# Signalling the first norm's rows, token blocks and filter table one by one, and moving two splits of a weight unit

### What does this kernel compute?

```python
h = layer_norm(x, ln0_g, ln0_b)
for i in range(DEPTH):                       # DEPTH = 2
    u = h @ w_in[i]                          # 1024 x 2560
    y_hy = hyena_mixer(u[..., :o_q], ...)    # its filters: sin(freq1*(z @ fw1 + fb1)), ..., (hdn @ fw3) * window
    ...
    h = layer_norm(DN_ALPHA * h + mix, ln1_g[i], ln1_b[i])
    y_moe = hier_moe(h, ...)
    ...
    h = layer_norm(DN_ALPHA * h + y_moe + y_ple, ln2_g[i], ln2_b[i])
```

### What was edited?

The four spread rows get a signal each, and TensorE's order becomes rows (first half) gain and bias, row (second half) gain, first transposes, row (second half) bias. Each token block of x has its own signal, so statistics of block 0 start when it has landed. The window table gets its own signal and is waited for where it is used. In the first norm VectorE computes half of the first unit's residue ahead of the turned banks and half behind them. At the end of layer one both engines split layer two's first unit ahead of the evacuated sum, and the `norm_and_turn` that follows has no split.

```diff
-        params_in = {n: signal(f"{n}_in", 16) for n in ("hy", "filt", "cols", ...)}
-        x_in = signal("x_in", 16)
+        params_in = {n: signal(f"{n}_in", 16) for n in ("hy", "filt", "win", "cols", ...)}
+        x_in = [signal(f"x_in{tb}", 16) for tb in range(TB)]
...
-                param("filt", L, WIN[:, :, :], A["c_win"])
+                param("win", L, WIN[:, :, :], A["c_win"])
...
# TensorE
-            for half in range(2):
-                for slot in range(2):
-                    ins = pe.matmul(BK[2 * half + slot][:, :], ONES[0:1, :], ROW[0:1, slot, 512 * half:512 * half + 512],
-                                    start=True, stop=True)
-            ins.then_inc(*small_ready.tick("ln0_rows"))
+            def first_row(half, slot):
+                pe.matmul(BK[2 * half + slot][:, :], ONES[0:1, :], ROW[0:1, slot, 512 * half:512 * half + 512],
+                          start=True, stop=True).then_inc(*small_ready.tick(("ln0_row", half, slot)))
+            first_row(0, 0)
+            first_row(0, 1)
...
+                if L == 0:
+                    first_row(1, 0)
                 turn(("h", L), X, DC, [dve_ready.at(("h_a", L))], groups=(0, 1), banks=(4, 5, 4, 5))
+                if L == 0:
+                    first_row(1, 1)
...
# ScalarE, end of the experts
-                elif L == 2:
+                elif L != 3:
                     split(FIRST_WIDTH[L])
                 for half in range(2):
                     if half == 0:
                         act.wait_ge(*small_ready.at(("down", L)))
                     else:
-                        act.wait_ge(unit_used, s.count(-1 if L in (1, 2) else 0))
+                        act.wait_ge(unit_used, s.count(-1 if L < 3 else 0))
                     act.activation(YH[:, half * 512:half * 512 + 512], BK[4 + half][:, :], ACT.Copy)\
                        .then_inc(*evac_a.tick(("yh", L, half)))
...
-                elif L != 2:
+                elif L == 3:
                     split(FIRST_WIDTH[L])
...
# VectorE, end of the experts
-                elif L == 2:
+                elif L != 3:
                     split(FIRST_WIDTH[L])
...
# VectorE, head
-            dve.wait_ge(*x_in.at("x"))
-            measure(X)
+            for tb in range(TB):
+                dve.wait_ge(*x_in[tb].at("x"))
+                for half in range(2):
+                    go(dve.bn_stats(NST[:, 2 * tb + half, :], X[:, tb, 512 * half:512 * half + 512]))
+            gather_stats()
+
+            def first_norm():
+                do(dve.tensor_scalar(RS[:, 0:TB], MV[:, 0:TB, 1], LN_EPS, None, ALU.add))
+                variance("ln0")
+                dve.wait_ge(*small_ready.at(("ln0_row", 0, 0)))
+                shift(X, 0, row_in_bank)
+                rooted("ln0", TB)
+                dve.wait_ge(*small_ready.at(("ln0_row", 0, 1)))
+                scale(X, 0, row_in_bank)
+                done(("h_a", 0))
+                dve.wait_ge(*small_ready.at(("ln0_row", 1, 0)))
+                shift(X, 1, row_in_bank)
+                split_part(0)
+                turn(("h", 0), DC, TH, TL, banks=(4, 5, 4, 5), groups=(0, 1))
+                split_part(1)
+                s.unit += 1
+                sync()
+                dve.wait_ge(*small_ready.at(("ln0_row", 1, 1)))
+                scale(X, 1, row_in_bank)
+                done(("h_b", 0))
...
                 if L == 0:
-                    norm_and_turn("ln0", small_ready.at("ln0_rows"), ("h_a", 0), ("h_b", 0), ("h", 0), row=row_in_bank)
+                    first_norm()
...
                 def window():
                     dve.wait_ge(*small_ready.at(("f3", L)))
+                    dve.wait_ge(*params_in["win"].at(L))
...
                 if L < DEPTH - 1:
-                    norm_and_turn(("ln2", L), rows_in.at(("ln2", L)), ("h_a", L + 1), ("h_b", L + 1), ("h", L + 1))
+                    norm_and_turn(("ln2", L), rows_in.at(("ln2", L)), ("h_a", L + 1), ("h_b", L + 1), ("h", L + 1),
+                                  then_split=False)
```

More of the change, by code:

```diff
@@ L350, in program @@
         first_rows = signal("first_rows", 16)
-        params_in = {n: signal(f"{n}_in", 16) for n in ("hy", "filt", "cols", "late", "route", "bias", "p", "mem", "cols2", "ws")}
-        x_in = signal("x_in", 16)
+        params_in = {n: signal(f"{n}_in", 16) for n in ("hy", "filt", "win", "cols", "late", "route", "bias", "p", "mem", "cols2", "ws")}
+        x_in = [signal(f"x_in{tb}", 16) for tb in range(TB)]
         out_done = signal("out_done", 16)
@@ L495, in _ @@
             for tb in range(TB):
-                sp.dma_start(X[:, tb, :], A["x"][0, tb * P:(tb + 1) * P, :]).then_inc(*x_in.tick("x"))
+                sp.dma_start(X[:, tb, :], A["x"][0, tb * P:(tb + 1) * P, :]).then_inc(*x_in[tb].tick("x"))
             for slot, n in enumerate(("ln0_g", "ln0_b")):
@@ L2102, in scale, with norm_and_turn @@
                                                 ALU.mult, ALU.add))
-            def norm_and_turn(key, rows, first, last, turned_key, banks=(4, 5, 4, 5), row=row_of):
+            def norm_and_turn(key, rows, first, last, turned_key, banks=(4, 5, 4, 5), row=row_of, then_split=True):
                 do(dve.tensor_scalar(RS[:, 0:TB], MV[:, 0:TB, 1], LN_EPS, None, ALU.add))
@@ L2114, in norm_and_turn @@
                 turn(turned_key, DC, TH, TL, banks=banks, groups=(0, 1))
-                split()
+                if then_split:
+                    split()
                 sync()
```

### Where does the old version spend its time?

One profiled execution on the slowest core, in us unless ns is written; L12 is line 12 of the kernel. 1 busy time (PEld: TensorE's weight loads), 2 busy tenths in 40 slices (PEclk: granted clock), 3 DMA queues, 4 the chain that ended last, 5 costly groups with the idle time before them and its releaser, 6 DMA issues.

```text
span 1583.8 us, 21383 instructions
## 1 busy us (share of the span) xinstructions
PE 1501.5 (95%) x7230; PEld 1231.5 (78%) x7230; DVE 1313.2 (83%) x1970; ACT 1040.2 (66%) x1523; POOL 105.0 (7%) x204
## 2 busy tenths in 40 slices
PE   7999999979999999989989999999898989999998
PEld 4887877857878778778878888888787768788886
DVE  5778899877877999876678999989886678999897
ACT  3555677745646677647447777777586557777775
POOL 4020000030205000020110000000000000000000
PEclk9999999989999999999989999999999989999999
DMA  8535699965437899864548999999542429999996
GB/s 284 176 115 168 193 344 346 326 209 185 163 118 239 276 354 327 278 192 139 149 155 264 360 361 358 363 332 358 181 140 80 135 96 355 358 358 360 357 333 225
DMA packets 307792, 400.27 MB, mean 253 GB/s; under 512 B 16716, under 2 KB 221260, under 8 KB 307428
## 3 DMA queue, kind: packets, MB, share of 16 engines
q1 hardware_dynamic: 298500, 382.00, 72.9%
q0 software_dynamic: 9184, 16.91, 3.7%
HBM read 397.80 MB, written 1.05 MB: 252 GB/s over the span
## 4 chain that ended last, share of the span: by engine, by line
PE 73%; DVE 18%; ACT 5%; issue 2%; DMA 2%; DVEq 0%; SPq 0%; ACTq 0%; POOLq 0%
PE bank L648 20%; PE bank L649 20%; PE bank L650 20%; DVE w_lo_at L2048 6%; PE bank L796 2%; ACT w_hi_at L1448 1%; PE bank L665 1%; PE bank L823 1%; PE bank L964 1%; DVE uc_at L2603 1%; PE bank L770 1%; PE bank L771 1%; DMA raw_at<-in_moe_w_down_dram 1%; DVE x_at L2095 1%; DVE t_lo_at L2070 1%
## 5 line engine op out<-in xcount | busy, mean ns | idle before, releaser
L2048 DVE TENSOR_TENSOR w_lo_at<-raw_at,w_hi_at 128x1024 fp32r<-128x1024 f32 (+1 forms) x730 | 853.6, 1212 | 92.1 <-ACT w_hi_at L1448 79.1
L1448 ACT ACTIVATE w_hi_at<-raw_at 128x1024 fp32r<-128x1024 f32 (+1 forms) x730 | 726.3, 1047 | 137.5 <-PE bank L650 73.0
L648 PE MATMUL bank<-w_hi_at,xs_hi_at 128*128 128x512 f32 x800 | 323.5, 404 | 3.6 <-DVE xs_lo_at L2448 1.6
L650 PE MATMUL bank<-w_hi_at,xs_lo_at 128*128 128x512 f32 x800 | 314.1, 393 | 0.0
L649 PE MATMUL bank<-w_lo_at,xs_hi_at 128*128 128x512 f32 x800 | 314.0, 393 | 0.0
L648 PE MATMUL bank<-w_hi_at,t_hi_at 128*128 128x512 f32 (+3 forms) x528 | 210.2, 398 | 17.9 <-DVE t_lo_at L2060 9.0
L650 PE MATMUL bank<-w_hi_at,t_lo_at 128*128 128x512 f32 (+3 forms) x528 | 202.9, 384 | 0.0
L649 PE MATMUL bank<-w_lo_at,t_hi_at 128*128 128x512 f32 (+3 forms) x528 | 202.8, 384 | 0.0
L648 PEld LDWEIGHTS bank<-w_hi_at,xs_hi_at 128*128 128x128 f32 x800 | 150.6, 188 | 36.4 <-issue 3.2
L650 PEld LDWEIGHTS bank<-w_hi_at,xs_lo_at 128*128 128x128 f32 x800 | 150.6, 188 | 34.4
L649 PEld LDWEIGHTS bank<-w_lo_at,xs_hi_at 128*128 128x128 f32 x800 | 151.0, 189 | 29.3
(11 more groups left out here) (517 smaller groups left out, 1726.3 us busy)
## 6 DMA issues: line engine op xcount, KB each, us to landing
raw_at<-in_moe_w_dram SPq DMA_DIRECT2D x192, 512.0 KB, 5.7
raw_at<-in_moe_w_gate_dram SPq DMA_DIRECT2D x128, 512.0 KB, 5.9
raw_at<-in_moe_w_up_dram SPq DMA_DIRECT2D x128, 512.0 KB, 7.3
raw_at<-in_moe_w_down_dram SPq DMA_DIRECT2D x128, 512.0 KB, 6.1
raw_at<-in_w_in_dram SPq DMA_DIRECT2D x40, 512.0 KB, 5.6
raw_at<-in_a_w_in_dram SPq DMA_DIRECT2D x20, 512.0 KB, 4.5
raw_at<-in_w_out_dram SPq DMA_DIRECT2D x16, 512.0 KB, 4.4
raw_at<-in_ple_wg_dram SPq DMA_DIRECT2D x16, 512.0 KB, 5.0
```

What stands on the lines that cost most here:

```text
L648: pe.matmul(out, ah, bh, start=start, stop=False, skip_group_check=loose)
L650: return pe.matmul(out, al, bh, start=False, stop=stop, skip_group_check=loose)
L1448: act.activation(WH[:, s.part(), a], RAW[:, s.slot(), a], ACT.Copy).then_inc(hi_half[i], 1)
L2048: dve.tensor_tensor(WL[:, s.part(), a], RAW[:, s.slot(), a], WH[:, s.part(), a].bitcast(F32), ALU.subtract).then_inc(split_half[i], 1)
```

### How long did it take before?

| | |
|---|---|
| median of 3 runs | 1585.32 us (1584.33 to 1590.67) |
| the profiled execution | 1585.57 us, span 1583.8 us |
| TensorE busy | 1501.5 us, 95% |
| VectorE busy | 1313.2 us, 83% |
| ScalarE busy | 1040.2 us, 66% |
| DMA | 400.27 MB, mean 253 GB/s |
| chain that ended last | PE 73%, DVE 18%, ACT 5%, issue 2%, DMA 2% |

### Faster or slower?

New time over old: 0.9952, so close to no change.

| | before | after |
|---|---|---|
| median of 12 runs | 1585.87 us | 1579.07 us (1577.0 to 1583.38) |
| ratio after / before | | 0.9952, 95% interval [0.9942, 0.9963] |
| span of the profiled execution | 1583.8 us | 1577.2 us |
| TensorE, VectorE, ScalarE busy | 1501.5, 1313.2, 1040.2 us | 1502.2, 1313.1, 1040.5 us |
| TensorE idle in front of matmuls, sum | 77.7 us | 70.5 us |

The work of the engines is the same; what went is idle time of TensorE. By the ratio the kernel is faster by 0.48%, with an interval of 0.37 to 0.58%; the two medians differ by 6.80 us, 0.43%.

What follows compares the result with a forecast made beforehand. It took the head's serial chain, in which TensorE waits, as the limit: 4.9 us from the head and net 0.8 from layer two sum to 5.7, perhaps another half from pace, giving 1579.2 us, range 1575.0 to 1583.5.

Steps and rivals of the forecast that it cites:

- The predicted reason for its lasting: Behind the head: TensorE is 95% busy elsewhere, so what the head gives is kept to the end.
- The sum of the head: Head of the program: first unit starts at 17.2 us instead of 22.1, 4.9 us gained of the norm's 5.3.
- One step of no weight: First norm in the head: ScalarE splits the first unit from 12.2 to 14.2 us, then copies the turned banks to 15.4.
- The step to layer two: End of layer one: unit starts at 344.4 us instead of 345.48, 1.1 gained; sum may slip 0.3; net 0.8 us.
- the pace of TensorE: First weight unit: following on other work, it may run at a higher pace, giving about another half microsecond.
- The predicted 5.7 us: Whole change: the sum of the gains in the head (4.9 us) and at layer two (net 0.8 us).

### Why was the prediction right, and which of its steps was not?

The prediction was 1579.2 us with a range of 1575.0 to 1583.5, most likely within 0.5% of before; the measurement was 1579.07 us, ratio to the kernel before 0.9952 [0.9942, 0.9963].

**The main cause.** TensorE waited in the head of the program for a chain that ran through four spread rows (the first norm's gain and bias), the first norm and the window table of the filter. With the rows signalled one by one, the first norm starts at 9.07 us instead of 14.35, and with the table signalled by itself nothing holds the filter's product that follows: the first weight unit starts at 17.32 us instead of 22.07. The head's change alone took 1581.1 us, a ratio of 0.9970 [0.9957, 0.9982]. The predicted reason for its lasting, that TensorE is busy nearly all the time behind the head, holds in the traces: the changed kernel is 3.79 us ahead at the second half of the first weight unit and 3.81 us at matmul 600, 97 us later. Two larger steps behind it, 0.74 us back between matmul 600 and 700 and 2.88 us more between 2200 and 2500, lie where nothing was changed and one of the two traces is at half the clock.

**Which part of the head does it.** The rows give half by themselves; the table's signal gives its half only behind them. With the rows in one go and everything else changed, the first unit starts at 21.25 us and the kernel took 1586.79 us, ratio 1.0003 [0.9988, 1.0018]. With the table joined to the filter's parameters and the rows apart, it starts at 19.67 and the kernel took 1581.25 us, ratio 0.9979 [0.9966, 0.9992]. So of 4.75 us at the first unit the rows give 2.40 without the table's signal, the table's signal 2.35 more behind them, and everything but the rows gives 0.82. Two waits in a row: taking away one uncovers the other. That holds for the start of the first unit. The measured time shows the rows' part, but not the table's: 1581.25 us without its signal, 1580.93 and 1579.07 us with it in two measurements of the whole change, and at the unit's second half only 1.44 us of its 2.35 are left.

**The sum of the head was right up to the start of the first unit.** Predicted: first shift at 8.9, transposes at 12.3, first unit at 17.2, 4.9 us gained. Measured 9.07, 12.38, 17.32 and 4.75. Of the 4.75 us, 0.16 are the constants' earlier landing in that trace; from their landing to the unit it is 14.95 us before and 10.36 and 10.35 us in two traces of the changed kernel, 4.6 us less. One step of no weight came otherwise: ScalarE split the first unit from 10.97 us on and not from 12.2, as the weights had landed earlier; it wasn't what TensorE waited for. The sum was right because each step was timed by durations of the trace in the engines' own order, so that what now ends last could be seen: TensorE's row four and filter product, not VectorE's banks, which were ready at 16.2 us. The token blocks' own signals start the statistics at 4.38 us instead of 5.77, and TensorE's first row held the shift 1.61 us longer than they did, so they gave nothing here; this was read from the trace, and no run had them alone. No run had the residue in two halves alone either: in the full change it costs nothing, and in the run with the rows in one go it held the unit for 0.81 us.

**The step to layer two was right at its unit, and half of it was carried on.** Predicted: moving the split of the unit's weights ahead of the evacuated sum takes away the wait of 1.11 us for the residue and lets the sum slip by 0.3, net 0.8. Measured in the kernel before with this part alone: 0.82 us from the sum's copy to the next layer's first unit (15.33 against 16.15), with a slip of 0.22; in the full change 0.83. From matmul 1500 to matmul 1600, around that step, the gain is 0.43 and 0.45 us (34.47 us before, 34.04 and 34.02): the step lies in a stretch at half the clock, which ends 4.0 us behind the unit's start in the kernel before and 4.9 us in the changed one, so that ten spacings of the unit at 0.43 us stand against eight. The prediction had no such term. The measured time can't show it (with this part alone 1585.02 us, ratio 0.9997 [0.9985, 1.0009]).

**The step that failed is the pace of TensorE.** The prediction added half a microsecond because the first unit now follows on other work and might run faster. In the two traces it is the other way: the unit starts 4.75 us earlier, but its second half only 3.79 us, as 7 of the first half's 11 spacings were at half pace before and all 11 in the changed kernel:

```profile
27.18 0.47 PE L648 MATMUL bank<-w_hi_at,t_hi_at 128*128 128x512 f32 x1
```

```profile
23.39 0.48 PE L648 MATMUL bank<-w_hi_at,t_hi_at 128*128 128x512 f32 x1
```

The first line is the start of the second half before, the other after. Such a delay comes without the new head too. With the same old head, the kernel that has only the step to layer two changed went 0.43 us a product through the whole first half, and its second half started at 28.65 us, 1.47 us later than in the kernel before. Between start of the unit and start of its second half it is 5.11 us before, 5.13 and 5.16 us in the kernels with the rows in one go and with the table joined to the parameters, and 5.85 to 6.29 us in four traces: two of the changed kernel, one of the head's change alone and one of layer two's change alone. The same four traces, and no others, also have a stretch at half the clock between 141 and 151 us, where the changed kernel loses another 0.74 us (3.81 us ahead at matmul 600, 3.07 at matmul 700). With the old head:

```profile
148.00:151.00 3.00, 3.00 (x9) 2.32 (x8) 2.89 (x4) 2.27 (x3) 0.00 (x0) 0.51 0.09 10
```

Together, the late rise and that stretch cost the changed kernel some 1.7 us. The pair stands in all three traces with the whole new head and in one of the two with the old; whether the new head makes it likelier is open. Against the two traces of the old head the new one is 3.79 and 5.26 us ahead at that point. The Trainium skill, page "TensorE: Matmul & The Clock Gate", section "What's actually happening", says that the number of slow matmuls at the start can differ from run to run of one kernel; the traces agree in part, with 7 and 11 slow spacings in two kernels that have the same head, but 11 in both traces of the changed kernel.

**Work ahead of the unit can move the pace; that it is worth anything isn't shown.** With three full-width products before the rows the second half of the unit started 2.1 us earlier than in the changed kernel, and the time was 1580.54 us, against 1580.93 us for the changed kernel on the same chip. Their ratios to the kernel before, 0.9966 [0.9950, 0.9981] and 0.9966 [0.9954, 0.9978], leave room for 2 us either way. Without the extra products, TensorE was busy with the spread rows and what follows from 6.96 us on, and the first unit's products stayed 0.43 us apart until 22.2.

**How much is the change worth?** By the traces 3.8 to 5.3 us in the head and 0.4 to 0.8 us in layer two, 4.2 to 6.1 in all. By the measured time 0.9952 [0.9942, 0.9963] in one measurement and 0.9966 [0.9954, 0.9978] in another, 7.6 and 5.4 us. The predicted 5.7 us and another half, 6.2 us or a ratio of 0.9961, is inside both intervals; 5.7 us alone, 0.9964, is just outside the first. The half had as its reason the pace of TensorE, which went the other way, so that the measured time came within 0.2 us of the predicted one is luck.

What the two measurements differ by is the granted clock. The changed kernel's twelve executions had 0.9814 in the mean in the first and 0.9803 in the second, and 0.001 of it goes with 1.4 us, which makes 1.5 us, just what their mean times differ by. Brought to one granted clock of 0.9805 by such a line for each kernel, the changed kernel stands at 1580.7 us in both measurements, and the kernel before at 1585.4 us (18 executions) and 1585.9 us (35 others). That gives an estimate of 4.7 to 5.2 us for the change. Why an execution gets more or less of the full clock stays open.

A difference of two single traces is worth less. The two that were compared first are 6.6 us apart, but from matmul 2200 to 2500, where nothing was changed, the trace before takes 68.05 us and seven others, with each half of the change alone among them, take 65.07 to 65.33; some 2.9 us of the 6.6 come from there. In that stretch the trace before has the granted clock at 0.66 in 516 to 521 us.

**A correction.** The description of the kernel ahead of the prediction says that the window table is asked for after the first half of the norm because its place in memory is used before. By the source nothing in the head uses it, so the wait would only hold the transfer back; no run took it away. It changes no number.

### What carries over to other kernels?

When several waits stand in a row ahead of the first big work, put the new order of every engine on one time axis with the trace's durations, and look for what ends last then: taking away one wait gives only the distance to the next one, here 2.40 us without and 4.75 us with the second. A transfer that is asked for earlier doesn't keep its old latency; look at how much the other queue still has to move at the new time, as here the table took 3.4 us behind 0.64 MB of weights and 5.8 us behind 2.5 MB. A wait that is taken away inside a stretch at half the clock gave only about half of its length to what follows, 0.4 us of 0.8. A difference of the spans of two single profiles holds other things than the change; set the same matmul of both traces side by side, look with further traces whether a step that lies elsewhere comes back, and compare the granted clock of the executions before reading a difference of 1 or 2 us in the times.

### What did the runs show of the hardware?

- The same window table landed 3.4 us after it was asked for when the weights' queue had 0.64 MB left, and 5.8 us after it when that queue had some 2.5 MB left; the DMA engines were full in both cases, with 376 and 387 GB/s. In the second case 1.51 MB of weights and nothing of the table moved in 3.9 us, then both moved together, 0.27 MB of the table's queue and 0.23 MB of weights in 1.3 us. The Trainium skill, page "DMA: Bandwidth & Descriptors", section "Queues, rings and completion order", says that each DMA engine takes the queues that have work in turn, packet by packet; the trace agrees for the last 1.3 us, and what held the table in the 3.9 us before isn't shown.
- The six passes of three spread rows, which read one partition of 128, took 5.48 us as TensorE's first work, and 3.50 us behind 4.9 us of full-width products, with a granted clock of 1.00 from 5.8 to 9.0 us. The clock fell back to 0.50 at 9.1 us and rose again at 19.4 us; without the extra products it rose at 22.6 us.
- The mean granted clock of an execution tells most of the scatter of its time: over 24 executions of the changed kernel from 0.978 to 0.983, 0.001 goes with 1.4 us of 1580.
- The profile's clock column reads 1.00 ahead of its first record. In the first 22 us of the changed kernel it says 1.00, while the first unit's products are 0.43 us apart, the spacing that stands beside a granted clock of 0.50 in 16 to 19.4 us of the kernel with extra products; the starts have to be read.
